# Local attention with sinks: the mask is added by VectorE in PSUM instead of by a TensorE product

## The chip, the core and the metric

The kernel runs on one core of a Trainium2 chip. The metric is the device time of one execution in microseconds (us), the median of three runs. The core has five engines that run their own instruction streams and meet only at semaphores: TensorE (PE; its weight loads are listed apart as PEld), VectorE (DVE), ScalarE (ACT), GpSimd (POOL) and SyncE (SP, which here only issues DMAs). Products of TensorE land in PSUM, an accumulator memory that VectorE and ScalarE can read and write.

## The reference

A decoder block with local attention and a gated branch, then a second block with a linear-attention mixer and a full-attention mixer, for 1024 tokens of width 1024. The change touches only the local attention of the first block, which is, cut to its core:

```python
scores = einsum(q_block, band(k)) / 8            # 8 blocks of 128 queries, 256 keys each (block before + own)
rel    = qi + 128 - kj                           # valid: 0 <= rel < 128, and no keys before block 0
scores = where(valid, scores, -1e30)
probs  = softmax(concat([scores, sink]))[..., :-1]   # one extra logit per head
out    = einsum(probs, band(v)) * silu(z_a)
```

There are 8 query heads that share 2 key-value heads.

## The kernel before

All products are in float32 precision, made of three products of parts: every operand is split into a high part (rounded to the format that TensorE takes) and a low part (the rest), and `three` issues high by high, low by high and high by low (lines 330 to 332). The dense projections (`gemm`) take one weight tile of 1024x128 at a time: 24 products of 512 columns for each half of the 1024 tokens, into the PSUM tensor `psG`. GpSimd splits the weights (`WH`, `WL`, lines 317 and 319) well ahead of TensorE.

Local attention (`pe_swa`, `act_swa`, `dve_swa`) runs in 16 steps u = 0 to 15. A step is one block of 128 queries (n = u // 2) and one group of four heads (r = u % 2), so even steps have r = 0, odd steps r = 1. The order of the work is written out by hand. On TensorE a step is:

1. Scores for four heads into two banks of `psA` (`pair(0)`, 128x1024). In each bank first a mask product (line 638: the identity `IDR` by two 128-column mask blocks `HIDE`, repeated for two heads, 512 columns, `start=True`), then for each of the two heads two products of 256 columns (lines 641 and 642), which add to it. The last one raises `s_full`.
2. The second half (24 products) of a gate projection.
3. After a wait for `prob_ready`: eight transposes of the probabilities `PR` (line 652) into the other two banks.
4. The first half (24 products) of the next gate projection.
5. After a wait for `pt_ready`: six products with the values.

VectorE, once `s_full` is there: the negated row maximum (line 1159, 128x1024 out of PSUM), the minimum with the sink (1160), a difference (1161), which raises `nm_ready`; in odd steps the splitting of the next block's queries, keys and values (`cut`, lines 1147 to 1151, five instructions); after `exp_done` the denominator (1165), its reciprocal (1166), and the normalising of the probabilities `PR` (1167), which raises `prob_ready`; later the low part of the transposed probabilities (1170). ScalarE does the four exponentials (828) between `nm_ready` and `exp_done`, and the high part of the transposed probabilities (834). `link` makes an instruction raise VectorE's own semaphore and the next one wait for it; `SWA_STEPS` is the number of such links in a step, 4 here, four steps to one turn of the loop.

In the last step the projection of stage 4 is replaced by the first products of the next stage (`pe_tokens`). The mask blocks are `hide_all`, `hide_prev` and `hide_cur`; blocks of the first 128 queries take `hide_all` for the keys before them.

Of the kernel before, what the change touches and what calls it, by code (L numbers as in the profile page):

```python
# [7 lines left out]
F32 = mybir.dt.float32  # L8
F32R = mybir.dt.float32r
I32 = mybir.dt.int32  # L10
ALU = mybir.AluOpType
# [3 lines left out]
P = 128  # L15
# [46 lines left out]
def build(nc, xT, pT, pos, cols, rows, mats, w_ada, w_tiles, ws_t, w_a2, ple_w, outT):  # L62
# [4 lines left out]
    def sb(name, shape, at, dt=F32):  # L67
        return nc.alloc_sbuf_tensor_at(name, shape, dt, offset=base + int(at * KB))

    def sem(name):  # L70
        return ctx.enter_context(nc.semaphore(name))
# [11 lines left out]
    IDR = sb("IDR", [P, P], CC, F32R)  # L83
    HIDE = sb("HIDE", [P, 3, P], CC + 0.5, F32R)
# [33 lines left out]
    SKA = sb("SKA", [P, 2, 2, 2 * P], 207, F32R)  # L118
    SKB = sb("SKB", [P, 2, 2, 2 * P], 211, F32R)
# [47 lines left out]
    psA = ctx.enter_context(nc.psum_tensor("psA", [P, 4, HALF], F32))  # L167
# [4 lines left out]
    def pair(b):  # L172
        return psA[:, 2 * b:2 * b + 2, :].rearrange("p a f -> p (a f)")

    def mat(name):
        return MATS[:, MAT[name], :]
# [43 lines left out]
    r_ready = sem("r_ready")  # L220

    class Chain:
# [5 lines left out]
        def link(self, ins):  # L228
            ins.then_inc(self.sem, 1)
            self.loc += 1  # L230
            self.eng.wait_ge(self.sem, self.it * self.per + (self.base + self.loc))
# [113 lines left out]
    def gemm(pe, t, u, slot, b, halves=(0, 1), kw=range(KC), ka=range(KC), begun=1, fill=None, free=True, release=False):  # L345


        if 0 in halves:
            pe.wait_ge(w_split, t + 1)
            if free:  # L350
                pe.wait_ge(psum_free, u - 1)
        mark = Begin(begun)

        def part(h, w, a, first, last):
            ws = slice(w * P, (w + 1) * P)
            xs = slice(h * HALF, (h + 1) * HALF)
            f, l = three(psG[:, 2 * b + h, :], WH[:, slot, ws], WL[:, slot, ws], AH[:, a, xs], AL[:, a, xs], first, last)
            mark.mark(f)
            return l

        kk = list(zip(kw, ka))
        if fill is None and not release:
            for h in halves:
                for n, (w, a) in enumerate(kk):
                    l = part(h, w, a, n == 0, n == len(kk) - 1)
        else:
            for n, (w, a) in enumerate(kk):
                if fill is not None:
                    pe.wait_ge(a_ready, KC * fill + a + 1)
                for h in halves:  # L370
                    l = part(h, w, a, n == 0, n == len(kk) - 1)
                if release and n < KC - 1:
                    l.then_inc(a_free, 1)
        if 1 in halves:
            l.then_inc(psum_full, 1)
# [248 lines left out]
    def pe_swa(pe):  # L624

        def body(it, first, last=False):
            for i in range(4):
                u, n, r = it * 4 + i, it * 2 + i // 2, i % 2
                if r == 0:
                    pe.wait_ge(qs_ready, n + 1)  # L630
                if first and i == 0:
                    pe.wait_ge(kv_ready, 2)
                    pe.wait_ge(r_ready, 2)
                else:
                    pe.wait_ge(prob_ready, u)
                for bank in range(2):
                    hide = HIDE[:, 0:3:2, :] if first and i < 2 else HIDE[:, 1:3, :]
                    nc.tensor.matmul(psA[:, bank, :], IDR[:, :], hide.unsqueeze(1).to_broadcast([P, 2, 2, P]), start=True, stop=False)
                    for j in (2 * bank, 2 * bank + 1):
                        out, q = psA[:, bank, (j % 2) * 256:(j % 2 + 1) * 256], QX[:, i // 2, r, j, :]  # L640
                        nc.tensor.matmul(out, q, SKA[:, i // 2, r, :], start=False, stop=False)
                        l = nc.tensor.matmul(out, q, SKB[:, i // 2, r, :], start=False, stop=j % 2 == 1)
                l.then_inc(s_full, 1)
                gemm(pe, T_G + u, U_G + u, (T_G + i) % 4, i % 2, halves=(1,), begun=0)
                pe.wait_ge(prob_ready, u + 1)
                if not (first and i == 0):
                    pe.wait_ge(o_read, u)
                else:
                    pe.wait_ge(ada_ready, 3)
                for hf in range(2):  # L650
                    for j in range(4):
                        l = nc.tensor.transpose(psA[:, 2 + hf, j * P:(j + 1) * P], PR[:, i % 2, j, hf * P:(hf + 1) * P], mat("ident"))
                l.then_inc(t_full, 1)
                if not (last and i == 3):
                    gemm(pe, u + (T_G + 1), u + (U_G + 1), (T_G + i + 1) % 4, (i + 1) % 2, halves=(0,))
                else:
                    pe_tokens(pe, T_VB, U_VB, [2, 3], 1, (0,))
                pe.wait_ge(pt_ready, u + 1)
                for hf in range(2):
                    _, l = three(psA[:, 2, :], VSH[:, i // 2, hf, :], VSL[:, i // 2, hf, :], PTH[:, hf, :], PTL[:, hf, :], hf == 0, hf == 1)  # L660
                l.then_inc(o_full, 1)

        gemm(pe, T_G, U_G, T_G % 4, 0, halves=(0,))
        body(0, True)
        with pe.Fori(1, 3) as it:
            body(it, False)
        body(3, False, True)

    def pe_tokens(pe, t, u, tiles, begun, units, free=None):
# [322 lines left out]
    link = chain.link  # L992
# [143 lines left out]
        g0 = COL["g_post"][0]  # L1136
        nc.vector.tensor_tensor(GG[:, :], ADA[:, 16:24], COLS[:, g0:g0 + KC], ALU.mult).then_inc(ada_ready, 1)

    SWA_STEPS = 4

    def dve_swa(dve):
        def cut(n, b):

            dve.wait_ge(qs_high, n + 1)
            for r in range(2):
                hs, to = slice(64 * r, 64 * r + 64), slice(64 * (1 - r), 64 * (1 - r) + 64)
                nc.vector.tensor_tensor(QX[to, b, r, :, :], Q[hs, :, bass.ds(n * P, P)], QX[hs, b, r, :, :].bitcast(F32), ALU.subtract)
            nc.vector.tensor_tensor(VSL[:, b, :, :], V[:, bass.ds(n, 2), :], VSH[:, b, :, :].bitcast(F32), ALU.subtract)
            for r in range(2):
                hs = slice(64 * r, 64 * r + 64)  # L1150
                l = nc.vector.tensor_tensor(SKB[hs, b, r, :], K[hs, bass.ds(n * P, 2 * P)], SKA[hs, b, r, :].bitcast(F32), ALU.subtract)
            l.then_inc(qs_ready, 1)

        def body(it, last=False):
            for i in range(4):
                u, n, r = it * 4 + i, it * 2 + i // 2, i % 2
                b = i % 2
                dve.wait_ge(s_full, u + 1)
                link(nc.vector.tensor_reduce(NMAX[:, b, :], pair(0).rearrange("p (j k) -> p j k", j=4), AX.X, ALU.max, negate=True))
                link(nc.vector.tensor_tensor(NM[:, b, :], NMAX[:, b, :], NSINK[:, 4 * r:4 * r + 4], ALU.min))  # L1160
                nc.vector.tensor_tensor(SDIF[:, b, :], NM[:, b, :], SINK[:, 4 * r:4 * r + 4], ALU.add).then_inc(nm_ready, 1)
                if r == 1 and not (last and i == 3):
                    cut(n + 1, (i // 2 + 1) % 2)
                dve.wait_ge(exp_done, u + 1)
                link(nc.vector.tensor_tensor(DENS[:, b, :], DEN[:, b, :], ESUM[:, b, :], ALU.add))
                link(nc.vector.reciprocal(RDEN[:, b, :], DENS[:, b, :]))
                nc.vector.tensor_tensor(PR[:, b, :, :], PR[:, b, :, :], RDEN[:, b, :].unsqueeze(2).to_broadcast([P, 4, 2 * P]),
                                        ALU.mult).then_inc(prob_ready, 1)
                dve.wait_ge(pt_high, u + 1)
                nc.vector.tensor_tensor(PTL[:, :, :].rearrange("p a f -> p (a f)"), pair(1),  # L1170
                                        PTH[:, :, :].rearrange("p a f -> p (a f)").bitcast(F32), ALU.subtract).then_inc(pt_ready, 1)

        for r in range(2):
            nc.vector.memset(SKB[64 * (1 - r):64 * (1 - r) + 64, :, r, :].bitcast(F32), 0.0)
        dve.wait_ge(kv_ready, 2)
        cut(0, 0)
        chain.loop(0, 4 * SWA_STEPS)
        body(0)
        chain.done(1)
        with dve.Fori(1, 3) as it:  # L1180
            chain.loop(it - 1, 4 * SWA_STEPS)
            body(it)
        chain.done(2)
        chain.loop(0, 4 * SWA_STEPS)
        body(3, True)
        chain.done(1)

    def dve_gate(dve, g, y, u):
# [1823 lines left out]
```

## Time and profile before

| | |
|---|---|
| time, median of 3 runs | 2238.28 us (2237.26 to 2239.0) |
| time of the profiled execution | 2238.4 us |
| its span | 2236.6 us |
| TensorE busy (share of the span) | 2157.7 us (96%) |
| TensorE weight loads busy | 1828.3 us (82%) |
| VectorE busy | 1190.7 us (53%) |
| ScalarE busy | 874.9 us (39%) |
| GpSimd busy | 544.5 us (24%) |
| mean granted TensorE clock | 0.986 of full |

The span is the profiled stretch from the first to the last instruction; the execution's own time is 1.8 us longer. The 16 steps of local attention lie between about 143 and 386 us. Each TensorE product is shown with its pipelined length (0.39 us for 512 columns), while such products start every 0.23 us, so what a product costs is read from the distance of two starts, and a busy share near 100% hides short pauses.

### The profile page before, as it was taken

What the parts mean: (1) busy time and instruction counts of PE and PEld (TensorE: products, weight loads), DVE (VectorE), ACT (ScalarE), POOL (GpSimd) and SP (SyncE); (2) the same over time, 40 slices, a digit from 0 to 9 for tenths busy, and PEclk for the clock granted to TensorE, in tenths of its full rate; (3) what the DMA queues carried; (4) which work ended last, traced back from release to release, by engine and by line L of the source; (5) the groups of instructions that cost most, each with busy time, mean ns of one, the idle gap of its engine ahead of it and who ended that gap; (6) DMA issues with size and microseconds to landing.
All of it is one profiled execution on the core that took longest, in us unless ns stands there. A gap on an engine that the chain in (4) does not pass through costs nothing.

```text
span 2236.6 us, 29151 instructions
## 1 busy us (share of the span) xinstructions
PE 2157.7 (96%) x11029; PEld 1828.3 (82%) x11029; DVE 1190.7 (53%) x1617; ACT 874.9 (39%) x1475; POOL 544.5 (24%) x292
## 2 busy tenths in 40 slices
PE   4989999999999999999999999999999999999997
PEld 4878888988888788998978887888888888877886
DVE  6843342351541634334254465666666667676745
ACT  3136554111112334234142224446646656555322
POOL 2222221333432213212323222211111111111520
PEclk9989999999999999999999999999999999999999
DMA  7412212211441121101131113111111011012202
GB/s 304 146 52 76 76 57 76 67 38 48 148 162 47 38 105 48 38 29 39 48 149 50 36 40 133 38 51 34 47 56 43 32 56 47 28 47 104 85 19 75
DMA packets 40566, 157.22 MB, mean 70 GB/s; under 512 B 5009, under 2 KB 5137, under 8 KB 39074
## 3 DMA queue, kind: packets, MB, share of 16 engines
q1 hardware_dynamic: 25568, 93.52, 12.1%
q10 hardware_dynamic: 14914, 62.50, 8.1%
q8 instruction: 63, 1.03, 0.2%
q14 instruction: 21, 0.17, 0.0%
HBM read 128.15 MB, written 21.04 MB: 67 GB/s over the span
## 4 chain that ended last, share of the span: by engine, by line
PE 85%; DVE 8%; issue 3%; ACT 2%; DMA 2%; ACTq 1%; DVEq 0%; SPq 0%
PE psG L330 22%; PE psG L331 21%; PE psG L332 21%; PE psA L2467 2%; PE psA L2448 1%; PE psA L2449 1%; PE psA L2465 1%; PE psA L2426 1%; PE psA L2464 1%; PE psA L330 1%; PE psA L332 1%; PE psA L331 1%; PE psA L2321 1%; PE psA L423 1%; DVE FDR L2766 1%
## 5 line engine op out<-in xcount | busy, mean ns | idle before, releaser
L330 PE MATMUL psG<-AH,WH 128*128 128x512 f32 x2076 | 842.9, 406 | 16.7 <-DVE AL L1301 5.5
L331 PE MATMUL psG<-AL,WH 128*128 128x512 f32 x2076 | 817.1, 394 | 0.0
L332 PE MATMUL psG<-AH,WL 128*128 128x512 f32 x2076 | 816.5, 393 | 0.0
L317 POOL TENSOR_SCALAR WH<-RAW 128x1024 fp32r<-128x1024 f32 x144 | 164.3, 1141 | 1614.9 <-PE psG L330 1140.6
L330 PEld LDWEIGHTS psG<-AH,WH 128*128 128x128 f32 x2076 | 394.2, 190 | 95.3 <-issue 10.7
L332 PEld LDWEIGHTS psG<-AH,WL 128*128 128x128 f32 x2076 | 393.9, 190 | 86.9
L331 PEld LDWEIGHTS psG<-AL,WH 128*128 128x128 f32 x2076 | 395.4, 190 | 66.9
L319 POOL TENSOR_TENSOR WL<-RAW,WH 128x1024 fp32r<-128x1024 f32 x144 | 380.5, 2642 | 12.0
L2623 ACT ACTIVATE psA<-psA,PB 128x512 f32<-128x512 f32 x192 | 106.4, 554 | 159.9 <-PE psA L2451 122.8
L2756 DVE TENSOR_TENSOR FTL<-psA,FTH 128x512 fp32r<-128x512 f32 x192 | 106.9, 557 | 113.0 <-ACT FTH L2630 109.9
L2766 DVE RECIPROCAL FDR<-psA 64x128 f32<-64x128 f32 x128 | 118.5, 942 | 33.8 <-PE psA L2467 30.9
L2750 DVE CUSTOM_DVE_ANT_0 JUNK<-psA,CB 128x128 bf16<-128x128 f32 (+7 forms) x128 | 96.8, 758 | 46.1 <-PE psA L2428 41.5
L330 PE MATMUL psG<-WH,AH 128*128 128x256 f32 x384 | 109.0, 284 | 0.0
L332 PE MATMUL psG<-WH,AL 128*128 128x256 f32 x384 | 108.7, 283 | 0.0
L331 PE MATMUL psG<-WL,AH 128*128 128x256 f32 x384 | 108.6, 283 | 0.0
L2630 ACT ACTIVATE FTH<-psA 128x512 fp32r<-128x512 f32 x192 | 94.5, 492 | 6.1
L1052 DVE TENSOR_TENSOR RS<-RS,SQ 128x1024 f32<-128x1024 f32 x30 | 56.6, 1886 | 34.2 <-ACT SQ L758 33.2
L331 PEld LDWEIGHTS psG<-WL,AH 128*128 128x128 f32 x384 | 73.7, 192 | 0.0
L330 PEld LDWEIGHTS psG<-WH,AH 128*128 128x128 f32 x384 | 73.7, 192 | 0.0
L332 PEld LDWEIGHTS psG<-WH,AL 128*128 128x128 f32 x384 | 73.7, 192 | 0.0
L2467 PE MATMUL psA<-FTL,FVH 128*128 128x512 f32 x192 | 68.3, 356 | 3.5 <-DVE FTL L2756 3.5
L746 ACT ACTIVATE AH<-Y 128x1024 fp32r<-128x1024 f32 x30 | 30.7, 1052 | 101.4 <-PE psG L332 88.0
(388 smaller groups left out, 3027.0 us busy)
## 6 DMA issues: line engine op xcount, KB each, us to landing
RAW<-w_tiles SPq DMA_DIRECT2D x144, 512.0 KB, 3.3
gates<-SIG ACTq DMA_DIRECT2D x16, 512.0 KB, 2.9
park<-X ACTq DMA_DIRECT2D x2, 4096.0 KB, 11.1
CB<-fox_c ACTq DMA_DIRECT2D x16, 512.0 KB, 4.3
X<-xT SPq DMA_DIRECT2D x4, 1024.0 KB, 12.1
WADA_SCALE<-w_ada SPq DMA_DIRECT2D x2, 2048.0 KB, 20.8
WADA_SHIFT<-w_ada SPq DMA_DIRECT2D x4, 1024.0 KB, 21.1
WADA_GATE<-w_ada ACTq DMA_DIRECT2D x1, 4096.0 KB, 12.6
```

Of the source, the lines that this page charges most:

```text
L317: nc.gpsimd.tensor_scalar(WH[:, i, :], RAW[:, i % RAW_SLOTS, :], 1.0, 0.0, ALU.mult, ALU.add).then_inc(w_high, 1)
L319: nc.gpsimd.tensor_tensor(WL[:, i, :], RAW[:, i % RAW_SLOTS, :], WH[:, i, :].bitcast(F32), ALU.subtract).then_inc(w_split, 1)
L330: first = nc.tensor.matmul(out, wh, xh, start=start, stop=False)
L331: nc.tensor.matmul(out, wh, xl, start=False, stop=False)
L332: return first, nc.tensor.matmul(out, wl, xh, start=False, stop=stop)
L1052: nc.vector.tensor_tensor(RS[:, :], RS[:, :], SQ[:, j % 2, :], ALU.add).then_inc(sq_used, 1)
L2467: nc.tensor.matmul(out, FVH[:, n, vs], FTL[:, j % 2, 0:w], start=False, stop=j in ENDS).then_inc(fpv_done, 1)
L2623: nc.scalar.activation(psA[:, j % 2, 0:w], psA[:, j % 2, 0:w], ACT.Exp, bias=PB[:, r, n:n + 1], scale=-1.0).then_inc(fexp_done, 1)
L2630: nc.scalar.activation(FTH[:, j % 2, 0:w], psA[:, j % 2, 0:w], ACT.Copy).then_inc(ft_high, 1)
L2750: nc.vector.tensor_tensor_reduce(out=JUNK[:, s % 2, 0:n], in0=pair((i + r) % 2)[:, 0:n], in1=CB[:, r, 0:n], scale=1.0, scalar=3e38, op0=AL ...
L2756: nc.vector.tensor_tensor(FTL[:, j % 2, 0:w], psA[:, j % 2, 0:w], FTH[:, j % 2, 0:w].bitcast(F32), ALU.subtract).then_inc(ft_ready, 1)
L2766: l = nc.vector.reciprocal(FDR[hs, cs], psA[ds, 2 + r, cs])
```

## The change

VectorE adds the two mask blocks, repeated for the four heads, to the 128x1024 scores in place in PSUM, ahead of the maximum; the link count goes from 4 to 5. The two mask products of a step go, and the first product of each head now starts its own accumulation. VectorE also waits once, before the first step, for the mask blocks that ScalarE wrote at the kernel's start.

```diff
                 for bank in range(2):
-                    hide = HIDE[:, 0:3:2, :] if first and i < 2 else HIDE[:, 1:3, :]
-                    nc.tensor.matmul(psA[:, bank, :], IDR[:, :], hide.unsqueeze(1).to_broadcast([P, 2, 2, P]), start=True, stop=False)
                     for j in (2 * bank, 2 * bank + 1):
                         out, q = psA[:, bank, (j % 2) * 256:(j % 2 + 1) * 256], QX[:, i // 2, r, j, :]
-                        nc.tensor.matmul(out, q, SKA[:, i // 2, r, :], start=False, stop=False)
-                        l = nc.tensor.matmul(out, q, SKB[:, i // 2, r, :], start=False, stop=j % 2 == 1)
+                        nc.tensor.matmul(out, q, SKA[:, i // 2, r, :], start=True, stop=False)
+                        l = nc.tensor.matmul(out, q, SKB[:, i // 2, r, :], start=False, stop=True)
...
-    SWA_STEPS = 4
+    SWA_STEPS = 5
...
                 dve.wait_ge(s_full, u + 1)
+                scores = pair(0).rearrange("p (j a k) -> p j a k", j=4, a=2)
+                hide = (HIDE[:, 0:3:2, :] if first and i < 2 else HIDE[:, 1:3, :]).bitcast(F32)
+                link(nc.vector.tensor_tensor(scores, scores, hide.unsqueeze(1).to_broadcast([P, 4, 2, P]), ALU.add))
                 link(nc.vector.tensor_reduce(NMAX[:, b, :], pair(0).rearrange("p (j k) -> p j k", j=4), AX.X, ALU.max, negate=True))
...
         cut(0, 0)
+        dve.wait_ge(r_ready, 2)
         chain.loop(0, 4 * SWA_STEPS)
```

Every line after line 637 moves up by two in the new kernel until the added lines of `dve_swa`.

On VectorE, this is the first odd step before the change, from the maximum to the normalising of the probabilities:

```order
L1159 TENSOR_REDUCE NMAX<-psA 128x4
L1160 TENSOR_TENSOR NM<-NMAX,NSINK 128x4
L1161 TENSOR_TENSOR SDIF<-NM,SINK 128x4
L1147 TENSOR_TENSOR QX<-Q,QX 64x512 x2
L1148 TENSOR_TENSOR VSL<-V,VSH 128x256
L1151 TENSOR_TENSOR SKB<-K,SKA 64x256 x2
L1165 TENSOR_TENSOR DENS<-DEN,ESUM 128x4
L1166 RECIPROCAL RDEN<-DENS 128x4
L1167 TENSOR_TENSOR PR<-PR,RDEN 128x1024
```

The same step on VectorE after the change (lines 1145 to 1149 are the splitting, 1168 is the normalising):

```order
L1159 TENSOR_TENSOR psA<-psA,HIDE 128x1024
L1160 TENSOR_REDUCE NMAX<-psA 128x4
L1161 TENSOR_TENSOR NM<-NMAX,NSINK 128x4
L1162 TENSOR_TENSOR SDIF<-NM,SINK 128x4
L1145 TENSOR_TENSOR QX<-Q,QX 64x512 x2
L1146 TENSOR_TENSOR VSL<-V,VSH 128x256
L1149 TENSOR_TENSOR SKB<-K,SKA 64x256 x2
L1166 TENSOR_TENSOR DENS<-DEN,ESUM 128x4
L1167 RECIPROCAL RDEN<-DENS 128x4
L1168 TENSOR_TENSOR PR<-PR,RDEN 128x1024
```

One instruction stands new at the head; nothing else changes its place. On TensorE, this is the scores block of the first step before the change, with the first product of the projection behind it:

```order
L638 MATMUL psA<-HIDE,IDR 128x512
L641 MATMUL psA<-SKA,QX 128x256
L642 MATMUL psA<-SKB,QX 128x256
L641 MATMUL psA<-SKA,QX 128x256
L642 MATMUL psA<-SKB,QX 128x256
L638 MATMUL psA<-HIDE,IDR 128x512
L641 MATMUL psA<-SKA,QX 128x256
L642 MATMUL psA<-SKB,QX 128x256
L641 MATMUL psA<-SKA,QX 128x256
L642 MATMUL psA<-SKB,QX 128x256
L330 MATMUL psG<-AH,WH 128x512
```

And after it:

```order
L639 MATMUL psA<-SKA,QX 128x256
L640 MATMUL psA<-SKB,QX 128x256
L639 MATMUL psA<-SKA,QX 128x256
L640 MATMUL psA<-SKB,QX 128x256
L639 MATMUL psA<-SKA,QX 128x256
L640 MATMUL psA<-SKB,QX 128x256
L639 MATMUL psA<-SKA,QX 128x256
L640 MATMUL psA<-SKB,QX 128x256
L330 MATMUL psG<-AH,WH 128x512
```

The two 512-column products are gone and eight 256-column products stand in a row. ScalarE, GpSimd and SyncE keep their instructions and order.

## Rows read from the trace of the kernel before

**Rows 1.** Windows of an odd and an even step (us; busy; PEclk; DMA share; GB/s).

```profile
218.35:233.73 15.38, 14.79 (x73) 12.22 (x72) 6.89 (x12) 8.10 (x17) 3.45 (x2) 1.00 0.19 69
233.73:248.51 14.78, 14.78 (x73) 12.22 (x72) 4.34 (x7) 10.03 (x21) 3.46 (x2) 1.00 0.21 69
```

**Rows 2.** Waits, 142 to 386 us (waiter, releaser; total us, times, longest).

```profile
DVE NMAX L1159 <- PE psA L642: 92.8, 16, 6.0
DVE DENS L1165 <- ACT ESUM L830: 19.1, 9, 2.2
PEld psA L652 <- DVE PR L1167: 10.7, 16, 1.0
```

**Rows 3.** Timeline, even step (start us, length, engine, line; idle before, releaser).

```profile
233.73 0.39 PE L638 MATMUL psA<-HIDE,IDR 128*128 128x512 f32 x1
233.96 0.28 PE L641 MATMUL psA<-SKA,QX 128*128 128x256 f32 x1
...
234.31 0.28 PE L642 MATMUL psA<-SKB,QX 128*128 128x256 f32 x1
...
234.43 0.40 PE L638 MATMUL psA<-HIDE,IDR 128*128 128x512 f32 x1
...
234.66 0.28 PE L641 MATMUL psA<-SKA,QX 128*128 128x256 f32 x1
...
235.02 0.29 PE L642 MATMUL psA<-SKB,QX 128*128 128x256 f32 x1
...
235.34 1.22 DVE L1159 TENSOR_REDUCE NMAX<-psA 128x4 f32<-128x1024 f32 x1 [5.96 <-PE psA L642]
...
239.47 1.22 DVE L1167 TENSOR_TENSOR PR<-PR,RDEN 128x1024 f32<-128x1024 f32 x1
...
240.38 0.39 PE L332 MATMUL psG<-AH,WL 128*128 128x512 f32 x1
240.75 0.85 PEld L652 LDWEIGHTS psA<-MATS,PR 128*128 128x128 f32 x8 [0.41 <-DVE PR L1167]
```

**Rows 4.** Timeline, odd step: splitting, normalising, TensorE's pause (columns as rows 3).

```profile
221.66 1.39 DVE L1147 TENSOR_TENSOR QX<-Q,QX 64x512 fp32r<-64x512 f32 x2
...
224.69 1.23 DVE L1167 TENSOR_TENSOR PR<-PR,RDEN 128x1024 f32<-128x1024 f32 x1
...
225.00 0.39 PE L332 MATMUL psG<-AH,WL 128*128 128x512 f32 x1
225.97 0.33 PE L652 MATMUL psA<-MATS,PR 128*128 128x128 f32 x1 [0.58 <-DVE PR L1167]
```

**Rows 5.** Line 638 over the whole run (durations min/median/max ns; first and last start).

```profile
L638 PE MATMUL psA<-HIDE,IDR x32: 389/392/396, 143.2 to 369.9; 128*128 128x512 f32 x32
```

**Rows 6.** VectorE groups by form (busy us, mean ns; idle before).

```profile
L1257 DVE TENSOR_TENSOR MB<-psG,GB 128x1024 f32<-128x1024 f32 x8 | 9.8, 1224 | 26.6 <-PE psG L332 26.6
L1025 DVE SCALAR_TENSOR_TENSOR psG<-WADA_SCALE,CACT,psG 128x1024 f32<-128x1024 f32 x4 | 5.2, 1290 | 0.1
L1717 DVE TENSOR_TENSOR KTL<-psA,KTH 128x1024 fp32r<-128x1024 f32 x4 | 4.9, 1213 | 0.0
```

**Rows 7.** Timeline, VectorE, a chain that adds in place in PSUM.

```profile
31.17 5.26 DVE L1025 SCALAR_TENSOR_TENSOR psG<-WADA_SCALE,CACT,psG 128x1024 f32<-128x1024 f32 x4
36.47 1.28 DVE L1025 SCALAR_TENSOR_TENSOR ASUM_SCALE<-WADA_SCALE,CACT,psG 128x1024 f32<-128x1024 f32 x1
```

**Rows 8.** Windows of three pauses of TensorE and the microseconds behind each.

```profile
111.56:113.48 1.92, 0.00 (x0) 0.03 (x1) 1.92 (x4) 0.00 (x0) 0.00 (x0) 1.00 0.00 0
113.48:117.48 4.00, 4.00 (x18) 3.33 (x19) 3.20 (x3) 0.00 (x0) 3.25 (x2) 1.00 0.27 66
809.98:811.71 1.73, 0.01 (x2) 0.00 (x1) 1.23 (x1) 1.52 (x2) 0.00 (x0) 1.00 0.71 272
811.71:815.71 4.00, 4.00 (x34) 4.00 (x35) 1.84 (x4) 0.00 (x0) 1.55 (x2) 1.00 0.00 0
1369.82:1371.91 2.09, 0.00 (x1) 0.03 (x1) 1.66 (x1) 1.95 (x3) 0.63 (x1) 1.00 0.20 33
1371.91:1375.91 4.00, 4.00 (x11) 3.14 (x12) 0.00 (x0) 0.00 (x0) 3.25 (x2) 0.62 0.31 115
```

More of the change, by code:

```diff
@@ L1152, in cut, with body @@
             l.then_inc(qs_ready, 1)
-        def body(it, last=False):
+        def body(it, first=False, last=False):
             for i in range(4):
@@ L1176, in dve_swa @@
         cut(0, 0)
+        dve.wait_ge(r_ready, 2)
         chain.loop(0, 4 * SWA_STEPS)
-        body(0)
+        body(0, True)
         chain.done(1)
@@ L1184, in dve_swa @@
         chain.loop(0, 4 * SWA_STEPS)
-        body(3, True)
+        body(3, last=True)
         chain.done(1)
```

## The prediction

> **What bounds the kernel now.** I read the page first: TensorE is busy 96% of the span, so the first thought is that any product taken from it is a gain. That share is an average over the run, and a product's shown length hides short pauses, so the second view is the one that decides: the waits of the stretch with the 16 attention steps. TensorE's weight loads for the transposes of the probabilities (line 652) wait for VectorE's normalising (line 1167) in all 16 steps, 10.7 us together, 1.0 us at most [rows 2]. The reader is to see the count: 16 of 16. There is no step in which TensorE arrives later than the probabilities.
>
> The third view is the timeline of one even and one odd step. In the even step the last product before the transposes starts at 240.38 and the normalising, which starts at 239.47 and takes 1.22, ends at 240.69; the transposes follow at 240.75 [rows 3]. Products of 512 columns follow each other at 0.23 (233.73 to 233.96) [rows 3], so without the wait the transposes would have begun at 240.61: TensorE loses 0.14 us there. In the odd step the last product starts at 225.00 and the transposes at 225.97, so it loses 0.97 - 0.23 = 0.74 us [rows 4], since VectorE first splits the next block (line 1147 on), which is longer than ScalarE's exponentials. That is why only 9 of the 16 denominators wait for ScalarE [rows 2], and why an odd step lasts 15.38 us and an even one 14.78 [rows 1].
>
> So from the last score product to the transposes a chain runs over VectorE, ScalarE and VectorE again: 240.75 - 235.02 = 5.73 us in the even step [rows 3]. TensorE has 24 projection products, about 5.45 us, to lay beside it. The chain is the longer one already, and every nanosecond put into it moves the transposes, and with them all that follows.
>
> **What the change removes.** Two mask products per step, 32 in all [rows 5]. What one costs is the distance to the next start: 233.96 - 233.73 = 0.23 and 234.66 - 234.43 = 0.23 [rows 3]. That is 0.46 us per step and 16 x 0.46 = 7.4 us. All of it counts: the products stand ahead of the last score product, so the whole rest of the step starts earlier by that much. The remaining score products keep their distance, 0.12 us (234.31 to 234.43) [rows 3]. Bounds: 0.46 if they do, and nothing if eight different weight loads in a row slow each other down (third rival below).
>
> **What it adds.** One VectorE addition of 128x1024 per step, reading and writing PSUM, and one link. The trace has no such two-operand addition with its output in PSUM. The nearest below is the same operation with one operand in PSUM and the output in SBUF: 1.224 us, or 1.213 at the shortest [rows 6]. The nearest above does a multiplication and an addition in place in PSUM: 1.290 [rows 6]. Four of these, each linked to the next, and then a fifth start 36.47 - 31.17 = 5.30 apart, 1.325 each, so a link costs 0.035 even behind a write to PSUM [rows 7]. The addition with its link is thus 1.25 to 1.325 us. I take 1.27, near the two-operand row, since the operation is the same and only the place of the output differs.
>
> Nothing hides it. It waits for the last score product, and everything on the chain waits for it: the maximum, the exponentials, in odd steps also the splitting (which stands behind it on VectorE and is itself on the path there), the denominator, the normalising. VectorE has been idle up to 6 us before the maximum [rows 2], but that idle time lies before the scores exist and can't be used. The Trainium skill, "Perfetto Trace Analysis", Identifying the Most-Contended Engine, would have the engine with the highest occupancy relieved first; by that rule alone the sum would be the 7.4 us of gain and nothing against it. Here the trace disagrees, since the busiest engine waits for VectorE 16 times out of 16 [rows 2].
>
> The other waits stay covered. The values' products wait for the low part of the transposed probabilities, which moves together with the transposes. Queries and keys of the next block are split before the normalising as now. ScalarE's exponentials get ready no later than now, while their input comes 0.8 us later, so they gain slack. VectorE's one wait for the mask blocks is for something written at the kernel's start. POOL and the DMA queues are released by TensorE's products and simply shift; they are at 3.45 us busy per step of 15 and a DMA share of 0.2 [rows 1]. The cost of all these: nothing, and if one were late, some tenths of a microsecond a step.
>
> **The sum.** Per step +1.27 - 0.46 = +0.81 us, with bounds of 1.25 - 0.46 = 0.79 and 1.325 - 0.46 = 0.87. Over 16 steps +13.0 us (12.6 to 13.9). Against the profiled execution of 2238.4 us (span 2236.6 and 1.8 around it, and 0.1 above the runs' median of 2238.28) that gives 2251.4 us, 2251.0 to 2252.3.
>
> **Rivals.**
>
> *The clock falls in the longer pauses.* In the odd steps TensorE's shown pause before the transposes grows from 0.58 [rows 4] to 1.85 us, in seven steps (the last odd step has no splitting); in the others it comes to some 1.3 us. The trace has two pauses of that size, 1.92 and 1.73 us, after which the granted clock stayed at 1.00, the 2.4 GHz level, and one of 2.09 us, after which it was 0.62 on average over the next 4 us, with the 1.2 GHz level in part of them [rows 8]. 1.85 lies between them and below the one that cost. A fall costs 4.0 x (1 - 0.62) = 1.5 us, all on TensorE's path. Two falls: 2254.4; four: 2257.4; all seven: 2262. For it speaks that the pause repeats every 30 us or so; against it, that both rows nearest to 1.85 kept the clock. The Trainium skill, "TensorE: Matmul & The Clock Gate", A second HAM failure mode: psum-queue depth-cycling, speaks against the change here: pauses between groups of products, frequent enough, make the clock swing between its two levels. By that rule alone the seven falls would come; rows 8 leave it open.
>
> *The added work is covered, and the removed products are pure gain.* This is the one that ends faster: 2238.4 - 7.4 = 2231.0. It would need the transposes to be held by something other than line 1167, so that the wait shown is only the last semaphore seen. The program has one more wait there, for ScalarE's reading of the step before, which is long done. It decides if the chain has over 0.8 us of slack; the rows show less than none. If half the addition were covered, the step would gain 0.46 and lose 0.64, +2.8 us, 2241, inside what counts as no change.
>
> *The removed products give nothing back.* Eight different weight loads then follow each other at 0.12 us while each is shown with 0.19. If loads set a pace of 0.19 in such a row, the seven distances grow by 0.07 each, 0.5 us, as much as the two products gave. Then the sum is 16 x 1.27 = +20.3, 2258.7. Against it: the eight transposes load eight different weights in 0.85 us, 0.11 each [rows 3].
>
> **How the numbers follow.** Forecast, all of the addition on the path and the clock kept: 0.60, 2251.4. Clock falls in some odd steps: 0.30, of which two thirds with four falls or fewer, below 2258. Nothing given back by the removed products: 0.04. Covered in part, 2241: 0.03; covered wholly, 2231: 0.03. The range of 2249.5 to 2259 holds the forecast with its bounds, and the clock cases up to five falls; some 15 in 100 lie outside. The median of three runs spans 1.7 us before, so under 0.2%, 4.5 us, is about what a measurement can't tell from no change. Slower by more than that needs over 2242.8: 0.94. Faster by more: 0.03. In between: 0.03.
>
> **What the new profile would show.** The addition (line 1159) at 1.22 to 1.29 us, 16 times, directly before the maximum with 0.035 between. From the last score product to the transposes 7.00 us in even steps and 7.6 in odd ones. Even steps of 15.6 us and odd ones of 16.2. The wait of the transposes' weight loads at 10.7 + 16 x 1.27 = 31 us, still 16 times. The stages behind 386 us unchanged and 13 us later. I am wrong on the chain if that wait grows by less than 16 us, on the removed products if eight score products take more than 8 x 0.12, and on the clock if windows around the odd steps show less than 1.00.

## The result, and the profile after

| | before | after |
|---|---|---|
| median | 2238.28 us (2236.4 to 2239.0, 5 runs) | 2250.8 us (2249.61 to 2251.18, 5 runs) |
| ratio | | 1.0058, 95% interval 1.0047 to 1.0068 |
| profiled execution (span) | 2238.4 (2236.6) | 2250.8 (2249.0) |
| TensorE busy | 2157.7 us | 2152.7 us |
| VectorE busy | 1190.7 us | 1215.4 us |

The changed kernel is 12.5 us slower. Its waits from 142 to 400 us, which answer to [rows 2] (waiter, releaser; total us, times, longest):

```profile
DVE psA L1159 <- PE psA L640: 85.0, 16, 5.5
PEld psA L650 <- DVE PR L1168: 30.9, 16, 2.3
DVE DENS L1166 <- ACT ESUM L828: 19.1, 9, 2.2
```

The row of line 650 is the one to compare. The wait of the transposes' weight loads for the normalised probabilities went from 10.7 to 30.9 us, in the same 16 waits. ScalarE's part of the chain is the same to a tenth (19.1 us, 9 times).

The timeline of one odd step, which answers to [rows 4] (start us, length, engine, line; idle before it and the releaser):

```profile
222.45 0.28 PE L640 MATMUL psA<-SKB,QX 128*128 128x256 f32 x1
222.77 1.23 DVE L1159 TENSOR_TENSOR psA<-psA,HIDE 128x1024 f32<-128x1024 f32 x1 [5.52 <-PE psA L640]
...
224.04 1.23 DVE L1160 TENSOR_REDUCE NMAX<-psA 128x4 f32<-128x1024 f32 x1
...
227.81 0.39 PE L332 MATMUL psG<-AH,WL 128*128 128x512 f32 x1
...
228.77 1.23 DVE L1168 TENSOR_TENSOR PR<-PR,RDEN 128x1024 f32<-128x1024 f32 x1
230.05 1.09 PE L650 MATMUL psA<-MATS,PR 128*128 128x128 f32 x8 [1.85 <-DVE PR L1168]
```

The addition takes 1.23 us and the maximum starts 1.27 us after it. From the last score product to the transposes it is 230.05 - 222.45 = 7.60 us, and TensorE's shown pause is 1.85 us where it was 0.58 [rows 4]. The addition over all steps (busy us, mean ns, idle before):

```profile
L1159 DVE TENSOR_TENSOR psA<-psA,HIDE 128x1024 f32<-128x1024 f32 x16 | 19.7, 1233 | 85.0 <-PE psA L640 85.0
```

Windows of the same odd step and of the even one behind it, which answer to [rows 1], and of the four microseconds behind one such pause, which answer to [rows 8] (span and length; busy of PE, PEld, DVE, ACT, POOL; PEclk; DMA share; GB/s):

```profile
222.45:238.66 16.21, 14.36 (x73) 11.85 (x71) 8.13 (x13) 7.84 (x16) 3.45 (x2) 1.00 0.19 66
238.66:254.25 15.59, 14.35 (x72) 11.84 (x71) 5.57 (x8) 10.29 (x23) 3.45 (x2) 1.00 0.19 64
...
230.05:234.05 4.00, 4.00 (x22) 3.45 (x23) 1.23 (x1) 2.84 (x3) 2.40 (x2) 1.00 0.01 4
```

The odd step grew from 15.38 to 16.21 us and the even one from 14.78 to 15.59 [rows 1]. Over all steps the odd ones are 16.15 to 16.21 and the even ones 15.58 to 15.66. The clock kept its full level, with 22 products in the four microseconds.

**Where the 12.4 us of the profiled executions lie.** The first transposes of the last step stand at 376.29 us before and at 388.48 after, 12.19 us apart. That is the last score product of the first step 1.26 us earlier (143.24 against 144.50), 15 steps longer by 12.18 us together, and the last step's chain longer by 1.27 (7.05 against 5.78). Of the 1.26 us, 0.46 are the two mask products of the first step. The other 0.80 are the end of a stretch at the low clock ahead of the attention. One microsecond of it before:

```profile
139.00:140.00 1.00, 1.00 (x4) 0.75 (x3) 1.00 (x1) 0.00 (x0) 0.84 (x1) 0.50 0.00 0
```

and after:

```profile
139.00:140.00 1.00, 1.00 (x5) 0.77 (x5) 1.00 (x1) 0.00 (x0) 0.54 (x1) 0.88 0.00 0
```

The granted clock came back about a microsecond sooner in the profiled execution after. No instruction there was changed, and in the kernel with the addition alone (below), which has the same mask products as the kernel before, the attention starts 1.2 us sooner than before. So this start differs from one profiled execution to another, and that part is no effect of the edit as far as these runs tell. Everything behind 388.48 takes 0.2 us longer than before.

### The profile page after: what moved, and what is told of

It is laid out like the page before. It is cut to its first block, busy times and chain, and to the rows that moved or that the text cites. A ratio compares the mean times of both kernels' runs of the same rounds, so it can differ in the third digit from the quotient of the medians.

```text
span 2249.0 us, 29112 instructions
## 1 busy us (share of the span) xinstructions
PE 2152.7 (96%) x10997; PEld 1823.7 (81%) x10997; DVE 1215.4 (54%) x1633; ACT 874.4 (39%) x1475; POOL 541.8 (24%) x292
## 4 chain that ended last, share of the span: by engine, by line
PE 82%; DVE 10%; issue 3%; ACT 3%; DMA 1%; ACTq 1%; DVEq 0%; SPq 0%
PE psG L330 21%; PE psG L331 20%; PE psG L332 20%; PE psA L2469 2%; PE psA L2450 1%; PE psA L2451 1%; PE psA L2467 1%; PE psA L2428 1%; PE psA L2466 1%; PE psA L330 1%; PE psA L332 1%; PE psA L331 1%; PE psA L2323 1%; DVE psA L1159 1%; DVE NMAX L1160 1%
## 5 line engine op out<-in xcount | busy, mean ns | idle before, releaser
L2768 DVE RECIPROCAL FDR<-psA 64x128 f32<-64x128 f32 x128 | 118.5, 941 | 33.8 <-PE psA L2469 30.9
## 6 DMA issues: line engine op xcount, KB each, us to landing
WADA_GATE<-w_ada ACTq DMA_DIRECT2D x1, 4096.0 KB, 12.4
```

The source lines that it names most:

```text
L2768: l = nc.vector.reciprocal(FDR[hs, cs], psA[ds, 2 + r, cs])
```

## The experiments

Theory: the chain from the last score product over VectorE, ScalarE and VectorE holds the transposes in every step; the addition is in it with its full length, and the mask products give back their 0.46 us in full. Rivals: the two parts act on each other; the removed products give nothing; the clock falls in longer pauses; the cost is somewhere else than at that wait. "Lost" below is the time from the last product's start to the transposes, less the 0.227 us that one product takes. Times are medians; the ratio is against runs of the kernel before in the same comparison.

**The addition alone**, the mask products kept (the mask is then added twice, which hides the same keys):

```diff
                 for bank in range(2):
+                    hide = HIDE[:, 0:3:2, :] if first and i < 2 else HIDE[:, 1:3, :]
+                    nc.tensor.matmul(psA[:, bank, :], IDR[:, :], hide.unsqueeze(1).to_broadcast([P, 2, 2, P]), start=True, stop=False)
```

With them the first product of each head adds to the mask again, as in the kernel before.

> The changed kernel with the two mask products put back, so VectorE adds the mask a second time (the scores hide the same keys; the output stays the reference's). Chain theory: the addition and its link, 1.233 + 0.035 us, stand on the path in all 16 steps, +16 x 1.268 = +20.3 over the kernel before, about 2258.6; even steps 16.05 us, odd ones 16.65, the transposes' weight loads wait 31 us in 16 waits. Rival (the products' removal is what made the other wait grow, and the addition alone is in part covered): clearly under +20, down to +12.5. Clock rival: above +22.

Measured: 2258.11 us, ratio 1.0091 (1.0074 to 1.0108) against 2237.18. Its profile gives even steps of 16.05 to 16.13 and odd ones of 16.60 to 16.67 us, and the waits row answers the forecast of 31 us:

```profile
PEld psA L652 <- DVE PR L1170: 31.1, 16, 2.3
```

So the addition costs 1.27 us a step on average, with its link, and none of it is covered. The step times are those expected to 0.08 us.

**The products' removal alone**, with no mask at all:

```diff
-                    hide = HIDE[:, 0:3:2, :] if first and i < 2 else HIDE[:, 1:3, :]
-                    nc.tensor.matmul(psA[:, bank, :], IDR[:, :], hide.unsqueeze(1).to_broadcast([P, 2, 2, P]), start=True, stop=False)
```

> The kernel before without the two mask products and without the addition; the mask is left out of the computation. Chain theory: -16 x 0.46 = -7.4 us against the kernel before, about 2230.9, since the products stand ahead of the last score product; the transposes' wait stays at 10.7 us. Rival (eight different weight loads in a row set a slower pace): -7.4 becomes 0 to -4. Rival (TensorE only waits longer for VectorE instead): the wait grows by 7.4 us and the time stays.

Measured: 2229.47 us, ratio 0.9961 (0.9947 to 0.9976). Even steps of 14.31 to 14.39 and odd ones of 14.88 to 14.94 us, on average 0.46 shorter than before. The eight score products keep their distance of 0.12 us:

```profile
216.05 0.28 PE L640 MATMUL psA<-SKB,QX 128*128 128x256 f32 x1
216.17 0.28 PE L639 MATMUL psA<-SKA,QX 128*128 128x256 f32 x1
```

and the wait stays:

```profile
PEld psA L650 <- DVE PR L1165: 10.6, 16, 1.0
```

Both rivals fall: eight weight loads in a row set no slower pace, and TensorE doesn't hand the gain back as a longer wait. The two parts alone give +20.9 and -7.7 us, together +13.2 against 12.5 measured for both at once: they add up within what the measurements can tell.

**Half an addition more, and a whole one more.** The first adds a second time to two of the four heads (128x512), the other to all of them, each with one more link a step. The edit of the first:

```diff
                 link(nc.vector.tensor_tensor(scores, scores, hide.unsqueeze(1).to_broadcast([P, 4, 2, P]), ALU.add))
+                link(nc.vector.tensor_tensor(scores[:, 0:2], scores[:, 0:2], hide.unsqueeze(1).to_broadcast([P, 2, 2, P]), ALU.add))
```

> The changed kernel with a second addition on half of the scores (128x512). Chain theory with the clock kept: the second addition is 0.70 us and 0.035 for its link, +16 x 0.73 = +11.7 over the changed kernel, 2262.5. Clock theory: TensorE then loses 2.2 us in even and 2.7 in odd steps; in the kernel with two whole additions some of the pauses with 2.7 and 3.2 us lost were followed by the low clock and cost 1.6 us each, so here the odd steps may fall now and then: 2262.5 to 2268, and if the clock falls only above 3 us lost, 2262.5 sharp.

> The changed kernel with the addition done twice. Chain theory with the clock kept: +16 x 1.268 = +20.3 over the changed kernel, 2271.1. Clock rival: TensorE's shown pauses become about 2.5 us in even and 3.1 us in odd steps, above the 2.09 us pause after which the clock fell; each fall costs 1.5 us or more, so 2274 with two falls up to 2295 with sixteen, and windows in the attention stage show a granted clock under 1.00.

Measured: 2268.58 us (2267.72 to 2272.13), ratio 1.0142 (1.0127 to 1.0158) against 2237.75, with the half; 2284.68 us (2279.69 to 2294.68), ratio 1.0219 (1.0188 to 1.0250) against 2237.18, with the whole. The chain alone would give 2262.5 and 2271.1. The rest is the clock. In the profile of the half addition most even steps are 16.3 to 16.4 us and odd ones 16.9, as the sum says, and four of the 15 step distances are 1.3 to 1.7 us longer: behind two odd pauses (2.69 us lost) and two even ones (2.13 and 2.19 lost). Together 6.2 us, and 2262.5 + 6.2 = 2268.7. Windows behind a pause that kept the clock (first row) and behind one that did not, both with 2.13 us lost:

```profile
219.27:223.27 4.00, 4.00 (x22) 3.46 (x23) 1.22 (x1) 2.84 (x3) 2.40 (x2) 1.00 0.00 0
...
320.57:324.57 4.00, 4.00 (x15) 3.56 (x16) 0.94 (x1) 1.98 (x2) 1.32 (x2) 0.58 0.00 0
```

With the whole addition, where 2.7 us are lost in even and 3.2 in odd steps, seven step distances are 1.5 to 1.6 us longer, 11.1 together: 2271.1 + 11.1 = 2282.2, against 2283.4 for the profiled execution. Windows behind two pauses of that kernel:

```profile
255.90:259.90 4.00, 3.95 (x22) 3.40 (x23) 1.22 (x1) 2.79 (x3) 2.34 (x2) 1.00 0.00 0
...
291.85:295.85 4.00, 4.00 (x15) 3.54 (x16) 0.94 (x1) 1.98 (x2) 1.33 (x2) 0.57 0.00 0
```

The pauses ahead of the two rows lose the same, 2.7 us; one is followed by 22 products in four microseconds, the other by 15. So the clock rival is a real mechanism, and for these steps it starts not far above the pauses of the changed kernel: with up to 2.02 us lost no step of its profile fell, nor of the profile of the addition alone; with 2.13 and more some did. Each of the two kernels makes all its pauses longer at once, so the runs don't tell what a single pause of a given length does. The number of falls also differs between executions of one kernel: at about 1.6 us each, the four times of the kernel with the whole addition stand for some 5 to 15 of them (an estimate).

**Projection products moved ahead of the transposes.** `AHEAD` chunks of three products of the next gate projection are issued before the wait for the probabilities instead of behind the transposes, except in the last step, which has none:

```diff
+        def piece(t, u, slot, b, cs):
+            if cs[0] == 0:
+                pe.wait_ge(w_split, t + 1)
+                pe.wait_ge(psum_free, u - 1)
+            for c in cs:
+                f, l = half_cut(psG[:, 2 * b, :], slot, c, LO)
+                if c == 0:
+                    f.then_inc(tile_begun, 1)
...
+                if not (last and i == 3):
+                    piece(*ahead, range(AHEAD))
                 pe.wait_ge(prob_ready, u + 1)
...
-                    gemm(pe, u + (T_G + 1), u + (U_G + 1), (T_G + i + 1) % 4, (i + 1) % 2, halves=(0,))
+                    piece(*ahead, range(AHEAD, KC))
```

`piece` issues the chunks `cs` of that projection's tile and raises `tile_begun` at the first one. The kernel before with one chunk:

> The kernel before with three products (0.68 us) of the next gate projection moved ahead of the transposes; the mask stays with TensorE. Chain theory: the losses of 0.14 us (even steps) and 0.74 us (odd steps) are filled, the odd ones up to 0.68: -(8 x 0.17 + 7 x 0.68) = -6.1 us, about 2232.2. Rival (waits of the transposes cost nothing in the kernel before): no change, 2238.

Measured: 2230.3 us, ratio 0.9970 (0.9958 to 0.9983) against 2237.74, a gain of 7.4 us where 6.1 was expected. In the profiles 6.7 us of it lie in the 15 step distances. The transposes' wait is nearly gone:

```profile
PEld psA L666 <- DVE PR L1181: 2.5, 8, 0.5
```

The kernel before did lose time at this wait, as the prediction read from its trace. The changed kernel with two and with three chunks:

> The changed kernel with six products (1.36 us) moved ahead of the transposes. Chain theory: even steps keep 0.1 us of their pause, odd ones 0.6: -15 x 1.36 = -20.4 us, about 2230.4. If ScalarE comes late in odd steps with nine products moved, this one loses less by it and lies nearer to its sum.

> The changed kernel with nine products (2.05 us) of the next gate projection moved from behind the transposes to ahead of them, so TensorE has 33 instead of 24 products beside the chain. Chain theory: the pauses of 1.47 us (nine steps) and 1.97 us (seven) are filled except in the last step, which has nothing to move, -(8 x 1.44 + 7 x 1.97) = -25.3 us, about 2225.5, 13 us under the kernel before: VectorE's addition is then free and the products' 7.4 us are a gain. If ScalarE's table loads and splitting (ready 10.55 us after the transposes, needed at about 9.8) come late in odd steps, up to 8 x 0.5 us less gain, 2229.5. Rival (the cost lies in something other than the wait for the normalised probabilities): within 2 us of the changed kernel, 2249 to 2251.

Measured: with two chunks 2236.97 us, ratio 0.9995 (0.9986 to 1.0004) against 2237.74; with three 2229.05 us, ratio 0.9962 (0.9948 to 0.9976) against 2237.18. The first misses its 2230.4 by 6.6 us, and lies farther from its sum than the second, not nearer as expected. The second meets its higher figure of 2229.5, but not for the reason given there. In both kernels the even steps are as expected (14.24 and 14.11 us) and the odd ones too long (15.58 and 14.91): from the last score product to the transposes it is 8.34 us in both, where 7.6 was due. The timeline of one odd step of the kernel with three chunks shows why:

```profile
220.78 1.05 POOL L317 TENSOR_SCALAR WH<-RAW 128x1024 fp32r<-128x1024 f32 x1 [9.97 <-issue]
221.00 1.89 DVE L1182 TENSOR_TENSOR PR<-PR,RDEN 128x1024 f32<-128x1024 f32 x1
221.91 3.24 POOL L319 TENSOR_TENSOR WL<-RAW,WH 128x1024 fp32r<-128x1024 f32 x1
```

The normalising, 1.23 us in the kernels without moved products, takes 1.89 here and up to 2.03 in the other odd steps; with two chunks it is 1.97 to 2.03 in the same seven steps. It starts 0.22 us after GpSimd's split of a weight tile, and both work on SBUF alone. The split is released by `tile_begun`, which the first product of a tile raises. With the products moved, the mark moved too, ahead by nine products and the eight transposes, 2.9 us, and the split fell on VectorE's last instruction of the chain. ScalarE's exponentials do come late in the odd steps with three chunks: they start 0.5 to 0.7 us behind the difference that releases them, where it is 0.04 to 0.10 with two chunks. VectorE's splitting hides nearly all of it; in four steps the exponentials end last, by about 0.1 us.

The Trainium skill, "SBUF — State Buffer", Who interferes with whom, says that a VectorE instruction with two SBUF inputs and a GpSimd instruction that reads SBUF contend. The same page of the Trainium skill, Summary: rules for kernel authors, says that the second one to issue is blocked until the first is through. The trace agrees, but for about 0.2 us: GpSimd's 1.05 us end at 221.83, and 1.06 us later, at 222.89, VectorE is done, where it takes 1.23 undisturbed. GpSimd's second instruction, started during VectorE's, is 3.24 us instead of 2.40.

**The mark left behind the transposes.** The same kernel with three chunks, and the first product behind the transposes raises `tile_begun`:

```diff
-                if c == 0:
+                if c == AHEAD:
                     f.then_inc(tile_begun, 1)
```

> The kernel with nine products ahead of the transposes, but the mark that lets GpSimd start its next weight split is raised at the first product behind the transposes, as in the kernel before, instead of at the first moved one. Theory (GpSimd's split, which then ran from 162.74 us beside VectorE's normalising at 162.85, stretched that SBUF-only instruction from 1.22 to 2.0 us in the odd steps): the normalising is back at 1.22 us in all 16 steps, odd steps go from 14.91 to about 14.15 us, -7 x 0.75 = -5.3 us, about 2223.8. Rival (ScalarE's late exponentials hold the odd steps): the odd steps stay at 14.9 us and the time at 2229.

Measured: 2226.17 us (2225.37 to 2226.26), ratio 0.9947 (0.9934 to 0.9961) against 2237.75. The normalising is back in all 16 steps (ns min/median/max), in this kernel

```profile
L1182 DVE TENSOR_TENSOR PR<-PR,RDEN x16: 1224/1224/1225, 149.0 to 361.2; 128x1024 f32<-128x1024 f32 x16
```

and it had been, with the mark at the first moved product,

```profile
L1182 DVE TENSOR_TENSOR PR<-PR,RDEN x16: 1224/1224/2028, 148.2 to 365.5; 128x1024 f32<-128x1024 f32 x16
```

Even steps are 14.1 us and odd ones 14.1 to 14.25, and TensorE loses at most 0.05 us in each of the first 15. The contention with GpSimd was the cause, and the exponentials, still as late as with the early mark, cost no more than those 0.05 us. The time came out 2.4 us above the 2223.8 expected: the odd steps gained 0.7 us each, but the stretch behind the last step's transposes is 1.7 us longer than in the kernel before. That is mostly the clock: from 828 to 832 us this profile shows a granted clock of 0.57 and 13 products, and the kernel before, in the same work at 842 to 846 us, 1.00 and 20 products. Why it fell there is open; TensorE is shown busy all of the four microseconds ahead of it.

This is the fastest kernel of the study: 11.6 us under the kernel before in the same comparison, and 24.6 under the changed one, with the same addition on VectorE. Beside the kernel before with one moved chunk, in which TensorE loses at most 0.07 us at this wait, its steps are 0.47 us shorter on average. That is what the two mask products take, so with the products moved the change itself is a gain.

**The mask products in the pause.** The kernel before, with TensorE doing the mask products for the next step once the exponentials have read the banks. The two products at the head of a step go (not shown); only the first step keeps them there:

```diff
+        def mask(first_block):
+            hide = HIDE[:, 0:3:2, :] if first_block else HIDE[:, 1:3, :]
+            for bank in range(2):
+                nc.tensor.matmul(psA[:, bank, :], IDR[:, :], hide.unsqueeze(1).to_broadcast([P, 2, 2, P]), start=True, stop=False)
...
+                if not (last and i == 3):
+                    pe.wait_ge(exp_done, u + 1)
+                    mask(first and i == 0)
                 pe.wait_ge(prob_ready, u + 1)
```

> The kernel before with the two mask products of a step issued into TensorE's pause ahead of the transposes of the step before, once the exponentials have read the banks. Chain theory: 0.46 us goes into the pause, which holds 0.14 to 0.20 us in even and 0.74 in odd steps, so -(8 x 0.17 + 7 x 0.46) = -4.6 us, about 2233.7. Rival (a product that waits for the exponentials blocks TensorE's queue): no gain or slower.

Measured: 2232.73 us, ratio 0.9979 (0.9970 to 0.9988) against 2237.74, a gain of 5.0 where 4.6 was expected. It is a cheap edit for the same mask cost that the change wanted gone, and it keeps the chain as it was; with three projection products in the same pause more of it is used.

## Why the prediction was right

- **What bounds.** Right, and shown in both directions: lengthening the chain lengthens the run (+1.27 us a step), and giving TensorE more to do beside it shortens the run (2230.3 and 2226.17 us).
- **The term removed**, 0.46 us a step: 0.46 on average in the kernel without the mask products.
- **The term added**, 1.27 us a step from a range of 1.25 to 1.325: the addition is 1.233 us and its successor starts 1.27 after it. The output in PSUM costs 9 ns over the two-operand row of 1.224 [rows 6]; the row with two arithmetic operations, 1.290, was the far end. The link behind a write to PSUM costs 0.035, as [rows 7] had it.
- **The sum**, +13.0 us: +12.5 between the medians, +12.4 between the profiled executions. The attention's own part is 12.18 over 15 step distances, where 15 x 0.81 = 12.15. The difference to 13.0 is the 0.8 us by which the low clock ended sooner, less 0.2 later in the run.
- **The steps' figures**: 15.6, 16.2, 7.0 and 7.6 us and a wait of 31 us were forecast; 15.58 to 15.66, 16.15 to 16.21, 6.98 to 7.06, 7.55 to 7.60 and 30.9 were measured.
- **The clock rival** did not come about in the changed kernel; its profile shows none in the attention, and none of the other four executions is more than 0.4 us above the profiled one. It was right to give it weight: the two experiments with a longer chain show falls of the clock from 2.13 us lost on, and the changed kernel's odd steps lose up to 2.01. Its price of 1.5 us was right as well, 1.3 to 1.7 measured. But its evidence was read too kindly. The prediction says that the trace of the kernel before has two pauses of this size and that both kept the clock. It has a third one, of 1.72 us, in which the clock fell:

```profile
1982.53:1984.25 1.72, 0.00 (x1) 0.03 (x1) 1.72 (x4) 1.70 (x2) 0.00 (x0) 0.88 0.00 0
1984.25:1988.25 4.00, 4.00 (x13) 3.36 (x14) 3.17 (x6) 3.96 (x6) 2.96 (x2) 0.63 0.00 0
```

  In the 4.5 us ahead of it TensorE had paused twice more, 0.3 and 0.4 us, and was busy 3.78 us. So the length of a pause alone doesn't settle it, and that the changed kernel's seven pauses of up to 1.85 us kept the clock was less certain than the two rows made it look.
- **Covered, or nothing given back**: both excluded, by the addition alone and by the removal alone.

The order of work was taken as given, so what the prediction did not weigh is how little TensorE work would have to move to turn the loss into a gain.

## What to carry to other kernels

Before work is moved from a busy engine to an idle one, look at which of them arrives last at the wait that joins them: here TensorE was 96% busy and still waited for VectorE in 16 of 16 steps, so 0.46 us taken from the one and 1.27 us given to the chain was a loss by their difference. When such a chain has to grow, move independent work of the waiting engine ahead of the wait first; with nine products moved and the mark left where it was, the same addition cost TensorE at most 0.05 us in each of the 15 steps that had something to move. Then check what the moved work releases, since a mark that moves with it can start another engine on top of the chain.

## What the runs showed of the hardware

- A float32 addition of 128x1024 in place in PSUM, second operand broadcast from SBUF, takes 1.233 us on VectorE (128x512: 0.699), against 1.224 with the output in SBUF.
- TensorE's granted clock can fall behind pauses that come once in a step of 16 to 17 us. Pauses that lost up to 2.02 us never lowered it in the attention stages profiled here; of those that lost 2.13 to 3.27 us some did, in no order that these profiles show (4 and 7 of 15 step distances), and each fall cost 1.3 to 1.7 us. Outside the attention, with shorter pauses close ahead, it fell in a shown pause of 1.72 us.
- A VectorE instruction of 1.23 us with both inputs in SBUF took 1.89 to 2.03 us when GpSimd's SBUF instruction had started 0.1 to 0.2 us before it. Where VectorE starts first, GpSimd is the one that waits: in an even step of the kernel with three chunks its split of 1.05 us took 1.67.
